# A second channel pair's raw weights in a place of their own, and another order of splits on a Trainium2 decoder block

**Profile.** The page is one execution under the profiler, slowest core; times in us unless marked ns, Lnnn a source line. Parts: engine busy times, 40 slices in busy tenths (PEclk is TensorE's granted clock), DMA queues, the critical chain, the costliest instruction groups (busy, mean ns, idle before and its releaser), DMA issues.

```text
span 968.2 us, 11495 instructions
## 1 busy us (share of the span) xinstructions
PE 946.8 (98%) x4424; PEld 780.0 (81%) x4424; DVE 655.6 (68%) x704; ACT 435.3 (45%) x652; POOL 199.8 (21%) x188
## 2 busy tenths in 40 slices
PE   7999999999999978999999999999999999999996
PEld 7988777778888766888888888888888888888885
DVE  4545786665655698777787778777776654535767
ACT  5534444444443463544454444444444454335352
POOL 1401000000111463222422243444431100000021
PEclk9999999999999989999999999999999999999999
DMA  7799971005322234458344354655556765767547
GB/s 229 230 332 238 208 141 44 23 22 174 131 87 87 85 89 153 141 144 226 108 131 150 101 130 110 141 109 141 121 109 179 213 226 188 255 200 238 183 156 271
DMA packets 114088, 151.15 MB, mean 156 GB/s; under 512 B 6265, under 2 KB 65905, under 8 KB 114033
## 3 DMA queue, kind: packets, MB, share of 16 engines
q1 hardware_dynamic: 100577, 118.63, 38.0%
q0 software_dynamic: 13456, 31.79, 16.5%
HBM read 113.17 MB, written 60.29 MB: 179 GB/s over the span
## 4 chain that ended last, share of the span: by engine, by line
PE 88%; DVE 5%; DMA 2%; issue 1%; ACT 1%; POOL 1%; SPq 1%; DVEq 0%; ACTq 0%; POOLq 0%
PE ps L1529 28%; PE ps L1530 28%; PE ps L1531 28%; PE ps L1539 1%; PE ps L1637 1%; PE ps L1660 1%; DMA out<-ob 1%; DMA wraw<-in_w_in 1%; DVE r_lo L1397 1%; PE ps L1638 1%; PE ps L1646 1%; PE ps L1664 1%; DMA wraw<-in_ffn_w_up 1%; ACT r_hi L926 0%; DVE ob L1492 0%
## 5 line engine op out<-in xcount | busy, mean ns | idle before, releaser
L1529 PE MATMUL ps<-hhi,whi 128*128 128x512 f32 (+1 forms) x256 | 96.4, 377 | 2.2 <-DVE hlo L1092 2.2
L1530 PE MATMUL ps<-hlo,whi 128*128 128x512 f32 (+1 forms) x256 | 93.6, 366 | 0.0
L1531 PE MATMUL ps<-hhi,wlo 128*128 128x512 f32 (+1 forms) x256 | 93.6, 366 | 0.0
L654 POOL TENSOR_TENSOR w_sums<-wraw 128x1024 f32<-128x1024 f32 x21 | 51.2, 2438 | 189.1 <-DVE w2lo L1413 64.3
L611 POOL TENSOR_SCALAR meansq<-sumsq 128x1 f32<-128x1 f32 x28 | 9.8, 349 | 381.2 <-ACT yg L1007 170.8
L1529 PEld LDWEIGHTS ps<-hhi,whi 128*128 128x128 f32 x256 | 49.1, 192 | 9.9 <-DVE hlo L1092 2.6
L1531 PEld LDWEIGHTS ps<-hhi,wlo 128*128 128x128 f32 x256 | 49.0, 191 | 7.6
L1530 PEld LDWEIGHTS ps<-hlo,whi 128*128 128x128 f32 x256 | 49.1, 192 | 7.4 <-issue 0.5
L966 ACT ACTIVATE yg<-ps,par_b 128x1024 f32<-128x1024 f32 x21 | 25.4, 1207 | 63.5 <-DVE ps L1423 63.5
L1351 DVE SCALAR_TENSOR_TENSOR yg<-ps,par_a,yg 128x1023 f32<-128x1023 f32 x22 | 28.2, 1282 | 28.1 <-ACT yg L966 28.1
L1365 DVE TENSOR_TENSOR w2lo<-wraw,w2hi 128x1024 fp32r<-128x1024 f32 x23 | 27.8, 1222 | 28.1 <-ACT w2hi L996 28.0
(11 more groups left out here) (243 smaller groups left out, 2712.4 us busy)
## 6 DMA issues: line engine op xcount, KB each, us to landing
wraw<-in_ffn_w_up SPq DMA_DIRECT2D x44, 512.0 KB, 5.3
s_dram<-in_ffn_w_down POOLq DMA_DIRECT2D x6, 2816.0 KB, 27.2
wraw<-r_dram SPq DMA_DIRECT2D x44, 256.0 KB, 3.4
wraw<-s_dram SPq DMA_DIRECT2D x44, 256.0 KB, 4.4
r_dram<-cst SPq DMA_DIRECT2D x33, 256.0 KB, 2.8
wraw<-act_dram SPq DMA_DIRECT2D x33, 256.0 KB, 3.5
wraw<-in_ffn_w_down SPq DMA_DIRECT2D x33, 256.0 KB, 4.4
wraw<-in_w_in SPq DMA_DIRECT2D x14, 512.0 KB, 9.3
```

The source lines that it names most:

```text
L654: pool.tensor_tensor(w_sums[:, 0:2, :], raw[:, 0:4:3, :], raw[:, 2:3, :].broadcast_to([P, 2, HALF]), ALU.add)\
L1529: pe.matmul(acc, w_hi, x_hi, start=first, stop=False, skip_group_check=looped)
L1530: pe.matmul(acc, w_hi, x_lo, start=False, stop=False, skip_group_check=looped)
L1531: return pe.matmul(acc, w_lo, x_hi, start=False, stop=last, skip_group_check=looped)
```

**Timings so far.**

| what | value |
|---|---|
| median of three runs | 970.15 us |
| profiled execution, its own time | 970.03 us |
| its span | 968.2 us |
| TensorE matmul busy | 946.8 us (98%) |
| VectorE busy | 655.6 us (68%) |
| ScalarE busy | 435.3 us (45%) |
| GpSimd busy | 199.8 us (21%) |
| TensorE busy, 340 to 345 us | 0.71 us |
| granted clock, 340 to 345 and 345 to 350 us | 0.84, 0.50 |

**Computes.**

```python
# SEQ = 1024 tokens, D_MODEL = 1024, D_FF = 2816, float32
for l in range(DEPTH):                     # DEPTH = 1
    h = rms_norm(x, norm_mix_pre[l])
    proj = einsum('bsd,de->bse', h, w_in[l])
    ...                                    # pooling, gated convolution, windowed attention
    x = x + rms_norm(einsum('bse,ed->bsd', mix, w_o[l]), norm_mix_post[l])
    h = rms_norm(x, norm_ffn_pre[l])
    up = causal_dwconv(einsum('bsd,df->bsf', h, ffn_w_up[l]), ffn_conv_w[l]) + ffn_conv_b[l]
    gate, val = split(up, 2, axis=-1)
    ff = einsum('bsf,fd->bsd', silu(gate) * val, ffn_w_down[l])
    x = x + rms_norm(ff, norm_ffn_post[l])
```

**Modification.**

`w_second` is a new name for memory that later holds difference 3 (`r_hi[3]`). The second pair's two loads go there, issued when the last output-projection tile is done. GpSimd forms the first weight sums ahead of the two quarter sums. Entry 0 of the first seven-product pair is rounded and split before the last tile's activations, entry 1 before the differences; the differences are made in the order 0, 1, 2, 3 instead of 2, 0, 1, 3, and difference 3, which overwrites `w_second`, waits for all four entries. Two folds of the first pair and two entries of the next move ahead of the value taps on VectorE. Function bodies that only moved are left out here.

```diff
@@ allocation
+        alloc(x2w, "under_w_second", [P, 3 * 4 * HALF])
+        w_second = alloc(x2w, "w_second", [P, 2, DM])
...
-                 1: r_full[1][:, :, :], 3: r_full[3][:, :, :]}
+                 1: r_full[2][:, :, :], 3: r_full[3][:, :, :]}
@@ waits for raw weights, and where pair 1 lies
+        def up_landed(engine, n):
+            pair = (n - UP0) // 2
+            if pair == 1:
+                engine.wait_ge(second_in, 32)
+            else:
+                engine.wait_ge(landed[up_slot(n)], 16 * (n // RAW + 1 - (pair % 2)))
...
+            if pair == 1:
+                return w_second[:, :, :].rearrange("p s (h c) -> p (s h) c", h=2)
@@ loads (SyncE), load_pair(p)
-                    if p <= 2:
-                        sp.wait_ge(r_split, p)
-                        if p == 2:
-                            sp.wait_ge(r_made, 1)
+                    if p == 2:
+                        sp.wait_ge(r_split, 1)
+                        sp.wait_ge(r_made, 1)
+                    elif p == 3:
+                        sp.wait_ge(r_split, 3)
...
             for t in range(NT):
+                if t == NT - 1:
+                    sp.wait_ge(wo_done, NT)
+                    for val in range(2):
+                        sp.dma_start(w_second[:, val, :].rearrange("p (k c) -> p k c", k=KD),
+                                     w_up_v[:, :, P + val * DFF:2 * P + val * DFF])\
+                          .then_inc(second_in, 16)
                 sp.wait_ge(x2_ready, t + 1)
...
-            for p in range(1, NF):
+            for p in range(2, NF):
@@ GpSimd
             pool.wait_ge(wo_done, NT)
+            pool.wait_ge(hrow_ready, 2 * NT)
             for q in x2_saved:
                 pool.wait_ge(q, 16 * NT // 2)
-            whole_quarter(1, 3)
-            pool.wait_ge(ht_split, 2 * NT)
-            whole_quarter(2, 1)
...
             for q in range(SEVEN):
                 sum_weights(q)
+                if q == 0:
+                    pool.wait_ge(ht_split, 2 * NT)
+                    whole_quarter(2, 2)
+                    whole_quarter(1, 3)
@@ ScalarE
+            act.wait_ge(hrow_ready, 2 * NT)
+            round_entry(0, 0)
             round_h(2 * NT - 1, h2hi)
...
+            round_entry(0, 1)
             act.wait_ge(neg_ready, 1)
+            round_difference(0)
             round_difference(2)
-            round_difference(0)
             start_plain(0, 0)
-            round_entry(0, 0)
             round_difference(1)
-            for i in range(1, 4):
-                round_entry(0, i)
-            round_difference(3)
+            round_entry(0, 2)
+            round_entry(0, 3)
             keep(0, 0)
             start_plain(0, 1)
             keep(0, 1)
+            act.wait_ge(u_split, 4)
+            round_difference(3)
             keep(0, 2)
+            round_entry(1, 0)
+            round_entry(1, 1)
             start_silu(0)
@@ VectorE
+            low_entry(0, 0)
             low_h(2 * NT - 1, h2hi, h2lo)
...
-            low_difference(2)
+            low_entry(0, 1)
             low_difference(0)
-            dve.wait_ge(quartered, 2)
+            dve.wait_ge(quartered, 1)
             dve.scalar_tensor_tensor(r_raw[1], r_raw[0], -1.0, r_raw[1], ALU.mult, ALU.subtract)\
                .then_inc(r_made, 1)
+            low_entry(0, 2)
+            low_difference(1)
             dve.wait_ge(r_made, 1)
+            dve.wait_ge(quartered, 2)
             dve.scalar_tensor_tensor(r_raw[3], r_raw[1], -1.0, r_raw[3], ALU.mult, ALU.subtract)\
                .then_inc(r_made, 1)
-            low_entry(0, 0)
-            low_difference(1)
-            low_entry(0, 1)
-            low_entry(0, 2)
+            dve.wait_ge(r_made, 2)
+            low_difference(2)
             low_entry(0, 3)
             low_difference(3)
             gate_taps(0)
+            fold(0, 0)
+            fold(0, 1)
+            low_entry(1, 0)
+            low_entry(1, 1)
             value_taps(0)
             gate_value(0, 1.0)
...
                 if q == 0:
-                    fold(q, 0)
-                    fold(q, 1)
-                    for i in range(4):
-                        low_entry(q + 1, i)
+                    fold(0, 2)
+                    low_entry(1, 2)
+                    low_entry(1, 3)
@@ TensorE, seven products of pair q == 0
-                    pe.wait_ge(r_split, 2)
+                    pe.wait_ge(r_split, 1)
                 seventh(q, 2, 1, 1, r_hi[0], r_lo[0], g1, True)
                 if q == 0:
-                    pe.wait_ge(r_split, 3)
+                    pe.wait_ge(r_split, 2)
...
+                if q == 0:
+                    pe.wait_ge(r_split, 3)
                 pe.wait_ge(kept, 3 * q + 3)
                 seventh(q, 5, 1, 0, r_hi[2], r_lo[2], v0, False)
```

More of the change, by code:

```diff
@@ L205, in build @@
         x2_.close()
+        x2w = ExitStack()
+        alloc(x2w, "under_w_second", [P, 3 * 4 * HALF])
+        w_second = alloc(x2w, "w_second", [P, 2, DM])
+        x2w.close()
         x2a = ExitStack()
@@ L269, in build @@
         out_saved = [sem(f"out_saved{i}") for i in range(4)]
+        second_in = sem("second_pair_landed")
         w_rounded = sem("w_rounded")
@@ L650, in sum_weights @@
                     n = UP0 + 2 * pair + val
-                    pool.wait_ge(landed[up_slot(n)], 16 * (n // RAW + 1))
+                    up_landed(pool, n)
                 if q >= 1:
@@ L859, in round_wo, with round_entry @@
                 round_weight(W_O0 + k, 0, wo_hi, k)
+            def round_entry(q, i):
+                pair = PLAIN + q
+                before = 4 * q + i - RING
+                if before >= 0:
+                    act.wait_ge(seven_done, 7 * (before // 4) + ENTRY_LAST[before % 4])
+                elif (4 * q + i) % RING >= 2:
+                    act.wait_ge(up_done, 2 * PLAIN)
+                if i in (0, 3):
+                    n = UP0 + 2 * pair + (i == 3)
+                    up_landed(act, n)
+                    raw = raw_blocks(pair)
+                    src = raw[:, 0:2, :] if i == 0 else raw[:, 3:4, :]
+                else:
+                    act.wait_ge(summed, 3 * q + (1 if i == 1 else 3))
+                    src = w_sums[:, 0:2, :] if i == 1 else w_sums[:, 2:4, :]
+                out = entry(q, i, False)
+                act.activation(out[:, 0:1, :] if i == 3 else out, src, ACT.Copy)\
+                   .then_inc(u_rounded, 1)
             def round_mix(t):
@@ L922, in round_difference @@
                 if i in (0, 2):
-                    act.wait_ge(r_taken, 4)
+                    act.wait_ge(r_taken, 8)
                 else:
@@ L928, in round_difference @@
                                ACT.Copy).then_inc(r_rounded, 1)
[L930 to L947, removed]
             def keep(q, which):
@@ L1028, in _ @@
                     start_silu(PLAIN + q - 1)
-                if q + 1 < SEVEN:
-                    round_entry(q + 1, 0)
-                if q >= 1:
+                    if q + 1 < SEVEN:
+                        round_entry(q + 1, 0)
                     for which in range(3):
@@ L1034, in _ @@
                 if q + 1 < SEVEN:
-                    for i in range(1, 4):
+                    for i in range(1 if q else 2, 4):
                         round_entry(q + 1, i)
@@ L1097, in low_h @@
                     dve.tensor_tensor(r_raw[0][:, t, :], r_raw[0][:, t, :], ps[:, b, :],
-                                      ALU.subtract)
+                                      ALU.subtract).then_inc(r_taken, 1)
                     dve.tensor_tensor(r_raw[2][:, t, :], ps[:, b + 1, :], r_raw[2][:, t, :],
@@ L1299, in _, with low_entry @@
                     norm_probs(u)
+            def low_entry(q, i):
+                dve.wait_ge(u_rounded, 4 * q + i + 1)
+                hi, lo = entry(q, i, False), entry(q, i, True)
+                raw = raw_blocks(PLAIN + q)
+                if i == 0:
+                    src = raw[:, 0:2, :]
+                elif i == 3:
+                    src, hi, lo = raw[:, 3:4, :], hi[:, 0:1, :], lo[:, 0:1, :]
+                else:
+                    dve.wait_ge(summed, 3 * q + (1 if i == 1 else 3))
+                    src = w_sums[:, 2 * i - 2:2 * i, :]
+                dve.tensor_tensor(lo, src, hi, ALU.subtract).then_inc(u_split, 1)
             def low_wo(k):
@@ L1395, in low_difference @@
             def low_difference(i):
-                dve.wait_ge(r_rounded, {2: 1, 0: 2, 1: 3, 3: 4}[i])
+                dve.wait_ge(r_rounded, {0: 1, 2: 2, 1: 3, 3: 4}[i])
                 dve.tensor_tensor(r_lo[i][:, :, :, :].rearrange("p t k c -> p (t k c)"),
@@ L1400, in low_difference @@
                                   ALU.subtract).then_inc(r_split, 1)
[L1402 to L1413, removed]
             def fold(q, which):
@@ L1465, in _ @@
                     low_step(3)
-                fold(q, 2)
+                if q:
+                    fold(q, 2)
                 gate_taps(PLAIN + q)
```

(6 more changed lines are left out.)

**Predicted.** TensorE's steady work, from the second seven-product pair's third product, waits for a VectorE and ScalarE chain that GpSimd delays. 5.1 + 1.7 - 0.7 = 6.1 us later; predicted 976.0 us, range 972.0 to 979.0.

**Outcome.** The kernel now needs 0.82% more time.

The changed kernel takes 977.94 us (median of four runs, 977.01 to 978.91) against 969.89 us: a ratio of 1.0082, 95% interval 1.0065 to 1.0100, about 8 us slower. The profiled execution took 977.42 us with a span of 975.6 us, 7.4 us more than before.

A forecast was written before the change was run, and what follows sets the result against it.

The forecast's parts named there:

- Which wait sets the end: The time follows the third product of the second seven-product pair (375.38 us); its wait absorbs TensorE's removed 4.9 us wait.
- The main cause: GpSimd and VectorE exclude each other when VectorE reads two SBUF operands; weight sums now precede quarter sums of 4.63 us each.
- The strongest counter-case: On VectorE, the two-operand scalar_tensor_tensor doesn't wait for the second quarter; difference 1 starts near 337 us: 968.8 us; faster 0.12.
- The terms of the sum: Start of the second seven-product pair's third product: 5.1 + 1.7 - 0.7 = 6.1 us later than 375.38.
- Difference 1: On VectorE, the first difference made from a quarter starts near 341.4 us instead of 336.25: 5.1 us later.
- Collisions of VectorE's later operations with the third pair's sums: The third pair's sums collide with differences 3, 2 and entry 3: about 1.7 us more.
- The gain behind it: The gate's start on ScalarE now runs beside two splits: 0.7 us back.
- The two short weight sums: Two of the three weight sums put ahead of the quarter sums: about 1.1 us each.
- The clock: At the later start of TensorE's steady work, a new standstill may also cost some clock; no size given.

**Why the prediction was right.**

**Which wait sets the end: right.** The forecast held that taking away TensorE's wait of 4.9 us for the first weight entry wins nothing by itself, since the time follows the third product of the second seven-product pair, which a chain on VectorE and ScalarE releases. In the full change the wait of 4.9 us went, TensorE stood 5.2, 3.7 and 3.7 us at later places instead, this product started 5.7 us later (381.10 for 375.38 us), and the kernel became slower. When two waits on GpSimd brought the product back to 375.48 us, the time came back too. With the early load added to the kernel before, and only difference 3 moved, the wait for the first entry grew to 7.0 us and the time was 972.0 us against 970.7; so the wait wasn't one for the transfer. No run takes the 4.9 us away and leaves all else.

**The main cause: right, and shown.** In these traces a GpSimd operation and a VectorE operation that reads two operands from SBUF don't run at once; one waits for the whole of the other. The change puts GpSimd's three weight sums ahead of its two quarter sums, and so the second quarter (until 341.02 us) comes to lie on VectorE's scalar_tensor_tensor, which took 6.69 us instead of 2.28; the later sums of the third pair then stretch three more operations, to 4.45, 3.26 and 1.76 us from 2.28, 2.29 and 0.68. With the quarter held back until that operation was over, and the third pair's sums until the last difference was split, the kernel took 970.4 us, the time of the kernel before (ratio 1.0006, interval 0.9996 to 1.0015), with all other orders of the change kept. With the quarter alone held back it took 975.4 us, with the sums alone 974.7. The forecast read this from rows of before: a split of 3.36 us that ended 1.1 us after a GpSimd sum, and two of 5.88 us together behind a quarter. It had the second quarter end near 339 to 341 us, and it ended at 341.02. The Trainium skill, in "SBUF — State Buffer", section "🔬 SBUF: two separate sides", calls it an exclusive lock on a shared port pair, held for the whole instruction, which VectorE also takes "with two SBUF inputs" against a GpSimd operation that reads SBUF. By that rule a scalar_tensor_tensor with both operands in SBUF waits too, and the trace agrees: 6.69 us beside the quarter, 2.28 us without it.

**The strongest counter-case, that this scalar_tensor_tensor wouldn't wait, fell** with its row of 6.69 us. It was priced at 968.8 us; even with the operation freed from the quarter and the third pair's sums out of the way the kernel took 970.4 us.

**The terms of the sum: two were mis-sized, and the errors nearly cancelled.** Difference 1 was forecast 5.1 us late; measured by its end it was 4.65. Collisions of VectorE's later operations with the third pair's sums were put at 1.7 us more; from difference 1 to the last difference another 2.5 us were lost (7.16 - 4.65). That is a balance, since the kernel before has such collisions too: with these sums held back, the last difference ended 4.7 us earlier. The gain behind it, from a start of the gate on ScalarE that runs beside two VectorE splits, was put at 0.7 us and was 7.16 - 5.72 = 1.4 us. In the kernel before, VectorE stood 1.33 us for this start of the gate (timeline, 367 to 400 us):

```profile
370.20 1.28 DVE L1351 SCALAR_TENSOR_TENSOR yg<-ps,par_a,yg 128x1023 f32<-128x1023 f32 x1 [1.33 <-ACT yg L966]
```

After the change two splits fill that time, and VectorE doesn't stand there. The two short weight sums were taken as 1.1 us each; alone they take 1.3. So the start of the third product was forecast 6.1 us late and came 5.7 us late, and that it came so close is in part luck: one term was 0.8 us too small, another 0.7 us too small with the opposite sign. The sum gives 970.15 + 6.1 = 976.25 us, where 976.0 was stated.

**The clock: named, but not in the sum.** The forecast said that a new standstill may cost some clock and gave it no number; the point of 976.0 us is low mainly for that reason. TensorE stood 3.7 us (2.6 before) ahead of this product, then the granted clock fell from 1.00 to 0.50, the lower of its two levels (1.2 GHz), for some 3.4 us, and the stretch from this start to the end grew from 592.8 to 594.5 us. With 14 extra matmuls in the wait, whose results nothing uses, the clock stayed at 1.00 and the kernel took 974.6 us instead of 977.9. From this product to the last matmul it then took 584.8 us, as before the change, where the changed kernel took 586.3: the filler gives back the 1.5 us of the clock, and the rest of the difference lies elsewhere. The Trainium skill, in "TensorE: Matmul & The Clock Gate", section "🔬 Part 1: The HAM clock gate (the "warmup" mystery)", says that the clock follows how busy TensorE has recently been, and this pair of runs agrees.

**What to carry to other kernels.**

A load that comes earlier lets its consumers start earlier too, and they may take a port or an engine from work that was on the path: before moving it, ask what it sets free and beside what that will run. A cheap engine, here GpSimd at 21% busy, can hold up a critical one. A wait that delays its non-urgent work can be the whole repair, but look at where that work lands: sums held back here freed 4.7 us of the chain and cost 1.3 us at their new place. And a standstill of TensorE is dear where nothing behind it has slack: it costs its length and, if the clock falls, a slow stretch of matmuls after it, 1.5 us here.

**What the runs showed of the hardware that wasn't expected.**

GpSimd and VectorE took turns, one operation each, when both had such operations ready. With the second pair's weights loaded early into the kernel before, a GpSimd sum of 512 elements took 3.2 us beside VectorE operations and 1.3 us at 352.97 us, where VectorE had none.

The length of a standstill alone doesn't tell whether TensorE's clock falls. A wait of 2.6 us left it at 1.00 in the kernel before, and one of 3.7 us was followed by 0.50 in the changed one. But with the early load alone TensorE stood 2.4 us, took up work at 366.18 us and ran at 0.50, and with both GpSimd operations held back it stood 3.0 us, took up work at 366.06 us and ran at 1.00. The windows of TensorE from 365 to 370 us, in this order:

```profile
365.00:370.00 5.00, 3.82 (x10) 0.66 0.69 262
365.00:370.00 5.00, 3.94 (x17) 1.00 0.36 137
```

Nor does the lower clock begin at a fixed place. In the changed kernel it was granted about 1 us after the first matmul (0.99 from 381 to 382 us, 0.50 from 382), and with both held back already at that matmul (0.79 us long, at 375.48 us). What decides this stays open here. Its price is steady: from the third product of the second pair to the last matmul the executions with no fall behind this product took 584.7 to 584.8 us (before, early load alone, wait filled), and those with one fall of some 3.4 us took 586.1 to 586.4 us (changed kernel, quarter held back, both held back). With the third pair's sums alone held back the clock stayed low for some 6 us from this product on, and the stretch took 587.6 us.
